# Rotation on VectorE, layer-norm application and bf16 cast on ScalarE, and the modulation of the tile two ahead placed between the gates

## The edit

The five operations of the rotation (product with the norm weights, two products with cosine and sine, two sums) move from GpSimd to VectorE, right behind the head norm `qn`. The cast of the rotated block to bf16 moves from GpSimd to ScalarE (`cast`). The layer-norm application moves from VectorE to ScalarE as scale and bias of an activation; VectorE computes the bias, minus mean times reciprocal deviation, once a tile (`lnr`). GpSimd keeps the product with the layer-norm weight (and the sample block's extra two operations). In the list of steps the modulation of the tile two ahead goes from the second block of a tile to between the gates at the start of the first; its squares and norm go to the end of the second block of the tile before. The layer-norm statistics stand earlier, and the gating product `z` stands ahead of `xh`. The waits follow the moved producers.

```diff
     def modulate(T):
-        return [("nrm", T, 0)] + [(k, T, j) for j in range(4) for k in ("xr", "h")]
...
-    steps = [("sq", tiles[0], 0)] + modulate(tiles[0]) + [("sq", tiles[1], 0)] + gelus(tiles[0]) + modulate(tiles[1])
+    steps = [("sq", tiles[0], 0), ("nrm", tiles[0], 0)] + modulate(tiles[0]) + [("sq", tiles[1], 0), ("nrm", tiles[1], 0)] + gelus(tiles[0]) + modulate(tiles[1])
     for B in blks[0:2]:
-        steps += [("qkv", B, 0), ("ss", B, 0), ("qn", B, 0), ("rope", B, 0)]
-    steps += stats(tiles[0]) + [("xh", B, 0) for B in tiles[0].full] + [("tqk", blks[0], 0)]
+        steps += [("qkv", B, 0), ("ss", B, 0), ("qn", B, 0), ("cast", B, 0)]
+        if B is blks[0]:
+            steps += [("tqk", B, 0)]
+    steps += [("lnst", B, 0) for B in tiles[0].full] + [("lnr", tiles[0], 0)] + [("xh", B, 0) for B in tiles[0].full]
+    steps += [("sq", tiles[2], 0), ("nrm", tiles[2], 0)]
...
-        before, after, after2 = tile(T.idx - 1), tile(T.idx + 1), tile(T.idx + 2)
+        before, after, after2, after3 = (tile(T.idx + k) for k in (-1, 1, 2, 3))
         proj = blks[i + 2] if i + 2 < len(blks) else None
         pairs = [] if before is None else ([0, 1, 2, 3] if len(T.blks) == 1 else [2 * B.b, 2 * B.b + 1])
         h1, h2 = pairs[:len(pairs) // 2], pairs[len(pairs) // 2:]
+        xs = modulate(after2) if first and after2 else []
         if first:
-            steps += [("sq", after2, 0)] if after2 else []
-            steps += gelus(after) if after else []
-        if last and after2:
-            steps += [("nrm", after2, 0)]
-        xs = [(k, after2, j) for j in range(4) for k in ("xr", "h")] if last and after2 else []
+
+            gl = gelus(after) if after else []
+            steps += gl[0:1] + xs[0:2] + gl[1:2] + xs[2:4] + gl[2:3]
+            if after:
+                steps += [("lnst", after.full[0], 0)]
+            steps += xs[4:5] + gl[3:4] + xs[6:7]
         steps += [("sc", B, 0)] if attn else []
         steps += [("wo", before, p) for p in h1]
         steps += [("mask", B, 0), ("sc", B, 1)] if attn else []
+        steps += xs[5:6]
         steps += [("xadd", before, p) for p in h1]
-        steps += xs[0:2]
         steps += [("qkv", proj, 0)] if proj else []
+        if last and after3:
+            steps += [("sq", after3, 0)]
 
         for C in mods[2 * i:2 * i + 2] if i < 2 else mods[i + 2:i + 3]:
             steps += [("mod", C, 0)]
         steps += [("mask", B, 1), ("pv", B, 0)] if attn else []
-        steps += xs[2:4]
+        steps += xs[7:8]
         if first and after:
-            steps += [("lnst", after.full[0], 0)]
+            steps += [("lnst", X, 0) for X in after.full[1:]]
         steps += [("tqk", blks[i + 1], 0)] if i + 1 < len(blks) else []
         steps += [("on", B, 0)] if attn else []
         steps += [("ss", proj, 0)] if proj else []
         steps += [("wo", before, p) for p in h2]
+        steps += [("qn", proj, 0)] if proj else []
         if first and after:
-            steps += [("lnst", X, 0) for X in after.full[1:]] + [("lnr", after, 0)]
-        steps += [("qn", proj, 0), ("rope", proj, 0)] if proj else []
+            steps += [("lnr", after, 0)]
         steps += [("to", B, 0)] if attn else []
-        steps += xs[4:]
         steps += [("xadd", before, p) for p in h2]
+        if last and after3:
+            steps += [("nrm", after3, 0)]
+        steps += [("z", B, 0)] if attn else []
+        steps += [("cast", proj, 0)] if proj else []
         if first and after:
             steps += [("xh", X, 0) for X in after.full]
-        steps += [("z", B, 0)] if attn else []
...
+                    elif kind == "xh":
+                        B = X
+                        gb = gz[B.fi % 2]
+                        for g in range(4):
+                            zg = gb[:, g * 128:g * 128 + 128]
+                            ins = e.activation(zg, zg, AF.Identity, bias=lnm[:, B.b, g:g + 1], scale=lnr[:, B.b, g:g + 1])
+                            if g == 0:
+                                ins._wait_ge(*DVE_LN.at((B.T.n, "shift")))
+                        ins.then_inc(*ACT_XH.up(B.n))
+                    elif kind == "cast":
+                        B, i, c0 = X, blks.index(X), 64 * X.h0
+
+                        if i > 0:
+                            e.wait_ge(*PE_TQK.at(blks[i - 1].n))
+                        e.activation(qkb[:, c0:640], qkn[:, c0:640], AF.Copy)._wait_ge(*DVE_ROPE.at((B.n, "hi"))).then_inc(*ACT_CAST.up(B.n))
...
-                        e.wait_ge(*ACT_LN.at((B.T.n, "rstd")))
-                        for g in range(4):
-                            zg = gz[B.fi % 2][:, g * 128:g * 128 + 128]
-                            ins = e.tensor_scalar(zg, zg, mv[:, B.b, g, 0:1], lnr[:, B.b, g:g + 1], ALU.subtract, ALU.mult)
-                        ins.then_inc(*DVE_XH.up(B.n))
+                    elif kind == "lnr":
+                        T, b0, nb = X, X.full[0].b, len(X.full)
+
+                        if T.idx > 0:
+                            e.wait_ge(*ACT_XH.at(tiles[T.idx - 1].full[-1].n))
+                        e.scalar_tensor_tensor(lnm[:, b0:b0 + nb, :], mv[:, b0:b0 + nb, :, 0], -1.0, lnr[:, b0:b0 + nb, :], ALU.mult, ALU.mult)._wait_ge(
+                            *ACT_LN.at((T.n, "rstd"))).then_inc(*DVE_LN.up((T.n, "shift")))
...
+                        q = heads(qkn[:, c0:640], n)
+                        a, t = heads(ra[:, 16 * B.h0:160], n, 16), heads(rt[:, 16 * B.h0:160], n, 16)
+                        cb_, sb_ = (tab[:, B.col:B.col + 1, :].to_broadcast([128, n, 16]) for tab in (cosN, sinN))
+                        if B is blks[0]:
+                            e.wait_ge(*TAB_IN.at((l, "gqk")))
+                        e.tensor_tensor(qkn[:, c0:640], qkn[:, c0:640], gqk[:, c0:640], ALU.mult)._wait_ge(*DVE_QN.at(B.n)).then_inc(*DVE_ROPE.up((B.n, "g")))
+                        e.tensor_tensor(a, q[:, :, 0:16], cb_, ALU.mult)._wait_ge(*DVE_ROPE.at((B.n, "g"))).then_inc(*DVE_ROPE.up((B.n, "cos")))
+                        e.tensor_tensor(t, q[:, :, 0:16], sb_, ALU.mult).then_inc(*DVE_ROPE.up((B.n, "sin")))
+                        e.tensor_tensor(q[:, :, 0:8], a[:, :, 0:8], t[:, :, 8:16], ALU.add)._wait_ge(*DVE_ROPE.at((B.n, "sin"))).then_inc(*DVE_ROPE.up((B.n, "lo")))
+                        e.tensor_tensor(q[:, :, 8:16], a[:, :, 8:16], t[:, :, 0:8], ALU.add).then_inc(*DVE_ROPE.up((B.n, "hi")))
...
-                    elif kind == "rope":
-                        B, i, n, c0 = X, blks.index(X), 10 - X.h0, 64 * X.h0
-                        q = heads(qkn[:, c0:640], n)
-                        a, t = heads(ra[:, 16 * B.h0:160], n, 16), heads(rt[:, 16 * B.h0:160], n, 16)
-                        cb_, sb_ = (tab[:, B.col:B.col + 1, :].to_broadcast([128, n, 16]) for tab in (cosN, sinN))
-                        e.tensor_tensor(qkn[:, c0:640], qkn[:, c0:640], gqk[:, c0:640], ALU.mult)._wait_ge(*DVE_QN.at(B.n)).then_inc(*POOL_ROPE.up((B.n, "g")))
-                        e.tensor_tensor(a, q[:, :, 0:16], cb_, ALU.mult)._wait_ge(*POOL_ROPE.at((B.n, "g"))).then_inc(*POOL_ROPE.up((B.n, "cos")))
-                        e.tensor_tensor(t, q[:, :, 0:16], sb_, ALU.mult).then_inc(*POOL_ROPE.up((B.n, "sin")))
-                        e.tensor_tensor(q[:, :, 0:8], a[:, :, 0:8], t[:, :, 8:16], ALU.add)._wait_ge(*POOL_ROPE.at((B.n, "sin"))).then_inc(*POOL_ROPE.up((B.n, "lo")))
-                        e.tensor_tensor(q[:, :, 8:16], a[:, :, 8:16], t[:, :, 0:8], ALU.add).then_inc(*POOL_ROPE.up((B.n, "hi")))
-
-                        if i > 0:
-                            e.wait_ge(*PE_TQK.at(blks[i - 1].n))
-                        e.tensor_copy(qkb[:, c0:640], qkn[:, c0:640])._wait_ge(*POOL_ROPE.at((B.n, "hi"))).then_inc(*POOL_ROPE.up((B.n, "cast")))
                     elif kind == "xh":
                         B = X
 
                         if B.fi >= NVG:
                             e.wait_ge(*PE_Z.at(B.n - NVG))
                         g = gz[B.fi % 2]
-                        e.tensor_tensor(vgb[B.fi % NVG], g, lng[:, 0, :], ALU.mult)._wait_ge(*DVE_XH.at(B.n)).then_inc(*POOL_VG.up(B.n))
+                        e.tensor_tensor(vgb[B.fi % NVG], g, lng[:, 0, :], ALU.mult)._wait_ge(*ACT_XH.at(B.n)).then_inc(*POOL_VG.up(B.n))
```

More of the change, by code:

```diff
@@ L103, in modulate @@
     def modulate(T):
-        return [("nrm", T, 0)] + [(k, T, j) for j in range(4) for k in ("xr", "h")]
+        return [(k, T, j) for j in range(4) for k in ("xr", "h")]
     def gelus(T):
         return [("zv", B, 0) for B in T.full] + [("u", T, p) for p in range(2)]
-    def stats(T):
-        return [("lnst", B, 0) for B in T.full] + [("lnr", T, 0)]
-    steps = [("sq", tiles[0], 0)] + modulate(tiles[0]) + [("sq", tiles[1], 0)] + gelus(tiles[0]) + modulate(tiles[1])
+    steps = [("sq", tiles[0], 0), ("nrm", tiles[0], 0)] + modulate(tiles[0]) + [("sq", tiles[1], 0), ("nrm", tiles[1], 0)] + gelus(tiles[0]) + modulate(tiles[1])
     for B in blks[0:2]:
```

(32 more changed lines are left out.)

## The program it belongs to

```python
h = _rmsnorm(x, p['g_attn']) * (1 + sc_a) + sh_a                    # modulation
q, k, v, zu, zv = jnp.split(h @ p['w_in'], IN_SPLITS, axis=-1)
q = _rope(_rmsnorm(q.reshape(b, t, N_HEADS, HEAD_DIM), p['g_q']), pos)   # rotation: 16 of 64 dims a head
k = _rope(_rmsnorm(k.reshape(b, t, N_KV_HEADS, HEAD_DIM), p['g_k']), pos)
a_out = attend(q, k, v, p['sinks'])                                 # window of 128
u = jax.nn.gelu(zu)
vg = _layernorm(jax.nn.gelu(zv).reshape(b, t, 4, 128), p['ln_g'], p['ln_b'])
s_out = _spatial_gate(u, vg, p['w_s'], p['b_s'])
x = x + g_a * (jnp.concatenate([a_out, s_out], axis=-1) @ p['w_out'])
```

## Baseline

| | |
|---|---|
| time, median of 3 (range) | 2042.89 us (2041.32 to 2044.46) |
| profiled execution: time, span of its slowest core | 2046.83 us, 2045.3 us |
| PE busy | 1685.3 us (82%) |
| DVE busy | 1234.4 us (60%) |
| ACT busy | 998.7 us (49%) |
| POOL busy | 623.3 us (30%) |
| 1200 to 1300 us (attention, layer 1): PE, DVE, ACT, POOL busy | 83.29, 58.49, 55.78, 26.87 us of 100 |
| 600 to 900 us (ConvFFN, layer 0): PE busy | 290.22 us of 300 |
| granted TensorE clock, 1200 to 1300 us and 600 to 900 us | 0.88 and 0.99 of full speed |

### One profiled run, no edit

How to read it: one execution, slowest core, us unless ns; L and a number is a source line. 1 busy time by engine, 2 the same in 40 slices (tenths; PEclk the granted TensorE clock), 3 DMA queues, 4 the chain that set the end, 5 groups by cost and what they waited for, 6 DMA issues and landing times.

```text
span 2045.3 us, 32846 instructions; the slowest of 8 cores (2032.4 to 2045.3 us)
## 1 busy us (share of the span) xinstructions
PE 1685.3 (82%) x11671; PEld 1043.3 (51%) x11671; DVE 1234.4 (60%) x2432; ACT 998.7 (49%) x1792; POOL 623.3 (30%) x825
## 2 busy tenths in 40 slices
PE   1367788775999989999992687886669999998999
PEld 0244455543555555555551354554446666665565
DVE  0256656664886389559821467477349938954882
ACT  1445555434566256537603555554256636653760
POOL 1123323240453155215400323232215404421440
PEclk9878898887999999999995788899769999999999
DMA  9951111024798299728447000000228648665845
GB/s 180 226 112 29 24 22 22 1 32 77 122 152 138 49 164 151 120 42 140 78 70 147 1 1 1 1 1 3 29 58 145 108 87 166 113 107 95 139 84 128
DMA packets 64262, 172.19 MB, mean 84 GB/s; under 512 B 14176, under 2 KB 17252, under 8 KB 63848
## 3 DMA queue, kind: packets, MB, share of 16 engines
q0 software_dynamic: 49600, 142.86, 43.0%
q1 hardware_dynamic: 14504, 27.24, 4.6%
HBM read 301.42 MB, written 11.49 MB: 153 GB/s over the span
## 4 chain that ended last, share of the span: by engine, by line
PE 59%; DVE 17%; DMA 9%; ACT 7%; issue 6%; POOL 2%; another core or an unknown queue 1%; DVEq 0%; ACTq 0%; POOLq 0%; SPq 0%
PE ps_qkv L395 16%; PE ps_pv L618 15%; PE ps_scores L395 13%; PE ps_ring L395 12%; DMA sb_OV<-w_ffn_in 4%; DVE sb_OV L888 3%; DMA sb_OV<-w_ada 3%; DVE sb_OV L859 2%; DVE sb_OV L894 2%; DMA sb_OV<-w_in 1%; DVE sb_OV L1020 1%; DVE sb_OV L1022 1%; ACT sb_OV L752 1%; ACT sb_OV L664 1%; DVE sb_OV L908 1%
## 5 line engine op out<-in xcount | busy, mean ns | idle before, releaser
L395 PE MATMUL ps_qkv<-sb_OV 128*128 128x370 bf16 (+4 forms) x2720 | 482.2, 332 | 46.8 <-DMA sb_OV<-w_ffn_in 17.8
L395 PE MATMUL ps_ring<-sb_OV 128*128 128x256 bf16 (+2 forms) x2216 | 340.3, 319 | 103.6 <-DMA sb_OV<-w_in 41.6
L1153 POOL TENSOR_TENSOR sb_OV<-sb_OV 128x368 bf16<-128x368 f32 (+2 forms) x264 | 260.3, 987 | 511.1 <-ACT sb_OV L786 510.0
L395 PEld LDWEIGHTS ps_qkv<-sb_OV 128*128 128x128 bf16 x2720 | 263.5, 99 | 239.2 <-issue 80.8
L395 PE MATMUL ps_scores<-sb_OV 128*128 128x370 bf16 (+2 forms) x2112 | 363.5, 325 | 0.0
L618 PE MATMUL ps_pv<-sb_OV 128*128 128x368 bf16 (+2 forms) x2112 | 346.5, 326 | 8.0 <-DVE sb_XT L998 8.0
L395 PEld LDWEIGHTS ps_ring<-sb_OV 128*128 128x128 bf16 x2216 | 225.8, 110 | 213.8 <-issue 170.1
L781 ACT ACTIVATE sb_OV<-ps_qkv,sb_small 128x368 f32<-128x368 f32 (+2 forms) x264 | 175.4, 667 | 241.0 <-PE ps_qkv L395 240.7
L618 PEld LDWEIGHTS ps_pv<-sb_OV 128*128 128x128 bf16 x2112 | 207.8, 99 | 144.3 <-issue 14.2
L395 PEld LDWEIGHTS ps_scores<-sb_OV 128*128 128x128 bf16 x2112 | 206.3, 98 | 136.4 <-issue 1.8
L781 ACT ACTIVATE sb_OV<-ps_scores,sb_small 128x368 f32<-128x368 f32 (+2 forms) x264 | 175.8, 666 | 75.7 <-PE ps_scores L395 75.4
(11 more groups left out here) (124 smaller groups left out, 1603.7 us busy)
## 6 DMA issues: line engine op xcount, KB each, us to landing
sb_OV<-w_ffn_in POOLq DMA_DIRECT2D x132, 512.0 KB, 7.2
sb_OV<-w_ffn_out POOLq DMA_DIRECT2D x48, 704.0 KB, 8.0
sb_OV<-w_ada POOLq DMA_DIRECT2D x48, 256.0 KB, 6.2
sb_XT<-xT SPq DMA_DIRECT2D x5, 2048.0 KB, 45.3
sb_OV<-w_ada POOLq DMA_DIRECT2D x16, 512.0 KB, 5.4
sb_OV<-w_in POOLq DMA_DIRECT2D x8, 896.0 KB, 37.5
yT<-sb_XT SPq DMA_DIRECT2D x2, 2944.0 KB, 16.4
sb_OV<-w_ada POOLq DMA_DIRECT2D x4, 1024.0 KB, 26.5
```

The source lines that it names most:

```text
L395: ins = e.matmul(out, a, b, start=i == 0, stop=i == len(pairs) - 1)
L1153: e.tensor_tensor(actT[:, f, o:o + B.OW], conv[0][v % NCV][:, 0:B.OW], conv[1][v % NCV][:, 0:B.OW], ALU.mult)._wait_ge(*ACT_SILU.at((A.n, ...
```

## Timing with the edit

New time over old: 1.0129, so slower.

The changed kernel took 2072.18 us (median; 2043.68 us for the kernel before on the same chip). The ratio is 1.0129, 95% interval 1.0115 to 1.0143: slower by 1.3%, where 3.5% faster had been forecast. Here and in the experiments, runs in which the cores of a die showed a lower clock are in the medians, but not in the ratios.

The account below looks back on a forecast made before the run. No engine is full in the attention halves; TensorE sets the pace but waits. Savings of 2.8 (modulation) and 1.8 us (mask), 4.6 us on 16 tiles, take 74 us from 2042.9: 1969, predicted as 1972 us, range 1930 to 2028.

Parts of the forecast that it names:

- VectorE saves about 2 us: Attention tiles: 5.7 us a tile of layer-norm applications leave VectorE, two rotations of 3.9 us a tile come to it.
- the mask no longer stands behind the applications: Second block of a tile, VectorE: the probability mask no longer queues behind the eight layer-norm applications; TensorE's wait was 3.6 us a tile.
- the wait of the gates for the modulation: Gate matmuls of a tile: modulation is finished most of a tile earlier, so TensorE's 2.8 us wait goes whole.
- The step that failed: ScalarE in a tile: gains 4.8 us of applications and casts, has room; only work directly ahead of an exponential costs.
- the mask's 3.6 us: TensorE's wait for the mask, per tile: half, 1.8 us, comes back, since rotations and casts now precede the second block's exponential.
- an application was priced at 0.27 us: Layer-norm application on ScalarE: eight a tile at 0.27 us each.
- the sum for ScalarE: ScalarE's added work per tile: eight applications of 0.27 us and two casts of at most five times that, 4.8 us.
- The rotation on VectorE was priced well: Rotation of one block on VectorE: a product at no more than 0.81 us and four small operations, 1.9 us.
- the prologue stays: Work ahead of the tile loops: its time was to stay unchanged, like the sample tile and ConvFFN.
- The strongest way to the other side: ScalarE's 4.8 us delay GELU and exponential, only 2.8 us come back: 2 us a tile more, 2075 us; slower 0.09.
- the sum: Whole kernel: 4.6 us a tile saved on 16 tiles, 74 us, taken from 2042.9 us, giving 1969 us.

## Afterwards

### Why the prediction was wrong

The main cause of the measured outcome is the order of work on ScalarE. The forecast was 1972 us and the kernel took 2072.18 us: the loops over tiles were to become 74 us shorter and became 13.4 us longer, and the openings of the two layers, forecast as unchanged, grew by 15.4 us. In the loops the change put on ScalarE a cast that has to wait for the rotation, and behind it eight layer-norm applications, and both stand ahead of the second block's first exponential. Engines keep their order, so the exponential, whose scores were ready, came late, and TensorE waited 4.39 us for it in a steady tile of layer 1, where it had not waited before. With cast and bias freed from the rotation (which stayed on VectorE) the wait fell to 1.70 us and the kernel took 1998.28 us, 74 us less than the changed kernel; with the applications alone moved behind the exponentials it took 2000.75 us; and with the rotation on GpSimd but the cast kept on ScalarE, so that the queue stood longer, it took 2110.71 us. With rotation and cast both back on GpSimd it took 1962.81 us: another 35 us went with the rotation on VectorE.

- The forecast that VectorE saves about 2 us and that the mask no longer stands behind the applications: right. VectorE's work fell by 2.1 us a tile (from 60% of a 37.66 us tile to 52% of a 39.33 us tile), and the 3.73 us wait of a steady tile for the mask disappeared.
- That the wait of the gates for the modulation, 2.8 us a tile, should go whole: half right. The gates no longer wait for the modulation (2.35 us in a steady tile before). They now wait 1.67 us for the output additions, which stand on VectorE right behind the rotation. The forecast had no term for work that the rotation pushes back on VectorE. Together with the slow clock behind it, this is most of what remains when ScalarE is freed: with rotation and cast both on GpSimd the gates didn't wait, took 7.12 us in place of 9.75, and the kernel took 1962.81 us in place of 1998.28.
- The step that failed: "ScalarE gains eight applications of 0.27 us and two casts ..., but it has room, and only what stands directly ahead of an exponential costs". The rule held in the main, and its use was wrong. For rotation and cast ahead of the second block's exponential the forecast gave up half of the mask's 3.6 us, 1.8 us a tile; the applications, which the step list puts in the same place, it took to cost nothing, and it had no term for the wait of the queue's first instruction. Ahead of that exponential stood 1.95 us of waiting for the rotation, 0.74 us of cast and 3.17 us of applications, and TensorE waited 4.39 us where it had waited for the mask 3.73 us before. The room was behind the second exponential, where ScalarE idled 3.37 us: with the applications put there the wait fell to 1.32 us, at the price of a later norm (a wait of 1.97 us in place of 0.71).
- A size: an application was priced at 0.27 us from a copy of 128 elements out of PSUM; eight of them, with scale and bias, took 3.17 us, 0.40 us each. The cast took 0.74 us, under the bound of 1.33 us, so that the sum for ScalarE, 4.8 us a tile, was about right: its work grew by 4.2 us. The rotation on VectorE was priced well, too: 1.9 us a block, measured 1.84. Not the amounts of work were wrong but where they stood.
- That the prologue stays: wrong. The two openings grew by 15.4 us, more than half of the 24 us by which the median span of the cores grew. The norm of the third tile stood there behind rotation, cast and application, and TensorE waited 10.29 us for its squares. With the squares put ahead of them the kernel took 2065.7 us, so this accounts for some 5 or 6 us, little of it in layer 0, where the squares then waited for their input. The rest of the openings' loss is unexplained.
- The strongest way to the other side, 2075 us with a chance of 9 in 100, came close in kind, and its number was hit by luck (2072.18 us). ScalarE's new work did reach TensorE. But the tiles were to become 2 us longer each, 32 us in all, because only the modulation's wait would go; in fact the mask's wait went too, a tile grew by 1.5 us in layer 0 and 1.7 us in layer 1, the loops by 13.4 us, and the openings, which that sum left alone, made up most of the difference.
- The clock had no term in the sum. Behind the 4.39 us wait the projection took 4.46 us in place of 2.77; from 1200 to 1400 us the granted clock was 0.85 (before: 0.92), and 0.96 with rotation and cast on GpSimd, measured on the same core 1. In these runs the removal of waits paid more than their length: with rotation and cast on GpSimd the waits of 4.39 and 1.67 us became 1.96 us and none, 4.1 us less, and the tile became 8.2 us shorter.

### What to carry to other kernels

Before work is moved to an engine with idle time, read on that engine's timeline what stands next in its order and who waits for it, and check that the moved instruction's own inputs are ready at that place; a slower engine on which nobody waits (here GpSimd, 4.1 us a block for rotation and cast) beat a faster one that blocks a queue. Put work that isn't urgent behind the last urgent instruction, where the engine idles, not ahead of the next one. When a step is moved in a loop's list, look also at the copy of that list ahead of the loop, where there is no other work to hide a chain.

### What the runs showed of the hardware

- The price of a wait on TensorE. Of the projection behind the 4.39 us wait the first three 512-column matmuls start 216 to 226 ns apart and the others 422 to 427 ns; in the gates behind the 1.67 us wait they start 380 to 427 ns apart, and 334 and 216 ns only at the last two. These are the higher and the lower of the two clock levels, 2.4 and 1.2 GHz. Behind the 1.96 us wait with the rotation on GpSimd the projection ran at full speed (2.77 us), behind the 1.70 us wait with cast and bias freed it didn't (4.46 us), so the length of the single wait does not decide it.
- VectorE beside GpSimd. From 1200 to 1400 us the modulation's product of 128x512 float32 took 1063 ns on VectorE in the kernel before, 680 ns in the changed kernel, where GpSimd has almost nothing to do, and 832 ns with the rotation back on GpSimd. The Trainium skill states in "SBUF — State Buffer" (Terms) that the two engines share a port pair under an exclusive lock, held for a whole instruction. The traces agree as far as they go: in the kernel before, the ten of these products that ran beside no GpSimd instruction took 675 to 681 ns, and the ten that ran beside one 681 to 2029 ns; a layer-norm application that ran beside none took 334 to 344 ns on VectorE, in the kernel before and with the application put back on VectorE. That the pair is locked and not shared no run shows.
